# A hybrid decoder layer on eight cores: four more places for weight loads, and GpSimd's broadcasts moved behind the means of x

## The chip, the cores and the metric

The kernel is one program on the 8 cores of one Trainium2 chip. The time is device microseconds of the slowest core. The kernel before takes 949.98 us (median of 3 runs, 949.03 to 950.18).

## The reference

One decoder layer on x of 256 tokens x 2048, in float32. Two token mixers run side by side on the same normed input, their outputs are gated per channel and merged, and a SwiGLU feed-forward follows.

```
xn   = rmsnorm(x, attn_norm_g)
cq, ckv, kr, q_nsa, kc, vc, ks, vs, kw, vw, g_nsa, g_merge = split(xn @ w_in)     # 2048 x 12208
MLA: q = rmsnorm(cq) @ w_uq ; k = rmsnorm(ckv) @ w_uk (+ kr) ; v = rmsnorm(ckv) @ w_uv ; causal attention, 16 heads
NSA: k_c = compress(kc), v_c = compress(vc): blocks of 32 keys, flattened (+ pe), @ w1, gelu, @ w2
     o = g0 * attend(q, k_c, v_c) + g1 * attend(q, ks, vs; chosen blocks) + g2 * attend(q, kw, vw; window)
h    = x + (sig(g_mla) * (o_mla @ w_proj_mla) + sig(g_nsa) * (o_nsa @ w_proj_nsa)) @ w_out
out  = h + (silu(hn @ w_gate) * (hn @ w_up)) @ w_down ,   hn = rmsnorm(h, ffn_norm_g)
```

## The kernel before

**Split of the work.** Four groups of cores take 64 tokens each; the two cores of a group share out the output columns of w_out and w_down. Everything that all tokens need (keys, values, latents) is computed on each core for all 256 tokens. Each core reads some 312 MB, nearly all of it weights, from HBM once.

**Units and loads.** A weight matrix is cut into tiles (512 columns or less, all the rows), a tile into units of one to several chunks of 128 rows. There are 628 units, in one fixed order; a unit's number below is its position in it. Units 0 to 223 multiply x by w_in (phase 0); 224 to 309 are MLA's up-projections woven with the compression MLP (phase 1); 310 on are the output projections with NSA attention, w_out, the feed-forward. One DMA, a load, brings two units (1 MB at most, 8 KB in each partition). There are 334 loads, numbered 0 to 333 in the order of their units. SyncE issues all of them, in this order, on one queue (line 930); before a load it waits (line 928 or 930) until the units that last lay in its place have been used by TensorE. One load that waits holds all behind it.

**Places.** `places` gives every load a place: a stretch of columns of one of the rooms listed in `sc.rooms`, the one whose last occupant comes earliest in the order. A room opens when named steps are done, and with an entry in `sc.room_ends` it takes no load whose last unit is at or past that position. Room 0 (32 KB of each partition) and room 1 (8 KB) are open always, room 5 (12 KB, where x lay) and 8 KB of room 2 once all pieces of x have been used by ScalarE, VectorE and GpSimd (`x_done`), room 5 up to the last unit of the vc tile (`vc_last`, unit 207). Room 6 (8 KB at 56 KB) is open from the start, and ends at the last unit of the first kc tile (`kc_last`, unit 167), as `kc_in` is written there. Behind unit 207, 12 KB of the ring `whi` open too.

**Precision.** For the tiles that need all 256 tokens, ScalarE rounds a unit to its high half (`whi`, line 942), VectorE subtracts (`wlo`, line 1190), up to 6 units ahead of TensorE, which then does three products (lines 1644 to 1646). Tiles for the core's own 64 tokens are plain float32 (line 1654).

**The start.** x comes in 8 pieces. For each, ScalarE and VectorE make `xT_hi` and `xT_lo`, ScalarE the squares, GpSimd the core's own scaled columns `xS` (line 1513). GpSimd's program opens with four broadcasts of vectors over the partitions (line 1503); these rows come in by small DMAs. VectorE reads the vectors in `gains` (lines 1217 to 1223), behind unit 32 or so, and `g_lat` in `lat_scale` (line 1246). Behind unit 16, TensorE sums the squares (`x_sums`, line 1685), having waited for the last squares and for the last piece of `xS`; behind unit 17 it forms the means (`x_means`, line 1690), and GpSimd makes the reciprocal roots (lines 1482 to 1524).

**Compression.** `done_kc` (ScalarE, two tiles, slots 0 and 1) writes `kc_in`; `turn_kc` (TensorE, three groups of columns c, two pairs of groups g) transposes it after `done_vc`; `flat` (GpSimd, line 1609) adds the position vectors and lays the keys out as `fk`, the values as `fv`. `done_uk` (ScalarE) and `done_uv` (VectorE) of the first pair of heads wait for `fv`.

Of the kernel before, what the change touches and what calls it, by code (L numbers as in the profile page):

```python
# [23 lines left out]
P = 128  # L24
# [3 lines left out]
TT = SEQ // P  # L28
# [51 lines left out]
KEYS = 3  # L80
ROOM_KB = (None, 72, 32, 0, 116, 36, 56, 108)
LOAD_UNITS = 2
# [131 lines left out]
def joined(groups):  # L214

    return [u for g in groups for u in g]
# [174 lines left out]
def schedule():  # L391
# [39 lines left out]
    for slot in range(2):  # L431
        t = kv_tile(wide(O_KC + slot * 2 * DK, 2 * DK))
        sc.empty(t, "done_kc", "act", slot=slot)
        if slot == 0:
            kc_last = t.last
    t = kv_tile(wide(O_VC, GROUPS * DV))
# [15 lines left out]
    scaled = sc.add(t.last, 5, Step("lat_scale", ("lat_scaled",), which="q", of=ms))  # L452
    lat_turns.append(sc.fill(t.last, LAT_TURN, "turn_lat_q", "act", [("cq", c) for c in range(RANK // P)], of=scaled))

# [17 lines left out]
    sc.fill_banks = (6, 7, 4, 5)  # L472
    for c in range(3):
        turns = [sc.fill(vc_last, 1 + c, "turn_kc", ("act", "dve")[g // 2], c=c, g=g, of=vc_done) for g in range(0, GROUPS, 2)]
        flats[c] = sc.add(vc_last, FLAT_AT + c, Step("flat", ("flat_made",), which=f"k{c}", of=turns, dead=lat_turns))
    turns = [sc.fill(vc_last, 4, "turn_vc", ("act", "dve")[g // 2], g=g, of=vc_done) for g in range(0, GROUPS, 2)]
# [170 lines left out]
    for n in range(FT):  # L647
        gate = post_tile(4, "h", [("w_ffn_gate", n * N, N)], KD, 2)
        up = post_tile(4, "h", [("w_ffn_up", n * N, N)], KD, 2)
        ff += gate.units + up.units  # L650
        sc.empty(gate, "done_ff_gate", "own", n=n)
        tanh = sc.add(gate.last, 3, Step("ff_tanh", ("ff_tanh",), n=n, of=gate.done, norm=h_norm))
        sc.empty(up, "done_ff_up", "own", n=n, tanh=tanh)
        sc.fill(up.last, 4, "turn_f", "act", [("f", 4 * n + c) for c in range(4)], n=n, of=up.done)
# [10 lines left out]
    for c in range(KD):  # L665
# [6 lines left out]
    sc.attention_after = [t.done for t in kv if t.banks == kv_banks[1]][-1]  # L672
    fk_last = [u for u in cmp_units if u["tile"].lhs == "fk"][-1]
    x_done = [(x_steps[-1], "x_lo"), (x_squares[-1], "x_sq"), (x_steps[-1], "x_own")]
    sc.rooms = [
# [6 lines left out]
        [(2 * UNIT,)],  # L682
        [(UNIT, (sc.x_means, "x_meant"))],
        [(HI_LATE, (mla_uk_last, "used")), (HI_COLS - HI_LATE, (kv_units[-1], "used"))],
    ]

    sc.room_ends = {5: vc_last, 6: kc_last, 7: gate_last}
    sc.finish(first, phase0 + phase1 + phase2 + heads_late(yn) + [u for t in wo for u in t.units] + ff + [u for t in down for u in t.units],
# [15 lines left out]
def build(nc, A, out):  # L704
    sc = schedule()
    LOADS, _, _ = transfers(sc)
    with ExitStack() as ctx:
# [74 lines left out]
        def over(name, shape, dt, kb):  # L782
            return at(name, shape, dt, FIXED + int(kb * KB))
# [27 lines left out]

        kc_in = over("kc_in", [P, TT, GROUPS, 2 * P], F32, 56)
        vc_in = over("vc_in", [P, TT, GROUPS * DV], F32, 44)
# [126 lines left out]
        def _(act):  # L940
# [24 lines left out]
            for s in sc.walk("act"):  # L965
# [45 lines left out]
                elif k == "done_kc":  # L1011
                    act.wait_ge(sem["used"], s.past(s["tile"].last, "used"))
                    for t in range(TT):
                        x = ps[s["tile"].banks[t]][:, 0:2 * DK].rearrange("p (g n) -> p g n", g=2)
                        dst = kc_in[:, t, 2 * s["slot"]:2 * s["slot"] + 2, :]
                        copy(dst[:, :, 0:DK], x, scale=rx[:, t:t + 1])
                        ins = copy(dst[:, :, DK:], x[:, :, 0:2 * P - DK], scale=rx[:, t:t + 1])
# [457 lines left out]
        def _(pool):  # L1475

            def fence():
                nc.gpsimd.drain()  # L1478
# [21 lines left out]

            pool.wait_ge(rows_in, 16 * len(spreads))
            for name, dst, row in spreads:
                nc.gpsimd.partition_broadcast(dst, row, channels=CROWS if name == "biases" else P)
                fence()
            nc.gpsimd.memset(eps[:], EPS).then_inc(rows_spread, 1)
            for s in sc.walk("pool"):
# [8 lines left out]
                elif k == "x_means":  # L1515
# [7 lines left out]
                    fence()  # L1523
                    nc.gpsimd.memset(eps[:], EPS).then_inc(sem["x_rstd"], 1)
                elif k == "lat_ms":
                    pool.wait_ge(sem["lat_ms"], s.past(s, "lat_ms"))
# [95 lines left out]
        def _(pe):  # L1622

            def turn(dst, src):
                rows = src.shape[0]
                return nc.tensor.transpose(dst, src, ident[0:rows, 0:rows])  # L1626
# [35 lines left out]
            for s in sc.walk("pe"):  # L1662
# [16 lines left out]
                elif k == "x_sums":  # L1679

                    pe.wait_ge(sem["x_sq"], s.past(s["squares"], "x_sq"))
                    pe.wait_ge(sem["x_own"], s.past(s["of"], "x_own"))
                    for c in range(KD):
# [34 lines left out]
                elif k == "turn_kc":  # L1718
                    pe.wait_ge(sem["free_act"], s.past(s["of"], "free_act"))
                    c0 = K_COLS[s["c"]]  # L1720
                    for j in range(2):
                        for t in range(TT):
                            ins = turn(fill_two(s)[:, j, t * P:(t + 1) * P], kc_in[:, t, s["g"] + j, c0:c0 + P])
                    ins.then_inc(sem["filled"], 1)
# [193 lines left out]
```

## Time and profile before

| | us |
|---|---|
| median of 3 runs | 949.98 |
| the profiled execution, its own time | 948.96 |
| its span (core 4, the slowest) | 947.2 |
| spans of the 8 cores | 942.6 to 947.2 |
| TensorE busy, matmul | 806.8 (85%) |
| VectorE, ScalarE, GpSimd busy | 273.9, 245.4, 101.0 |
| bytes moved, mean rate | 312.59 MB, 330 GB/s |

The page gives the span in 40 slices. The DMA line stands at 8 or 9 tenths in all of them but the last, TensorE's at 9 for the first 24 slices and at 5 to 7 after. The granted clock is full (9 tenths or more) throughout. The span is 1.8 us shorter than the execution's own time. "DMA share" in a table by stage is the mean busy share of the core's 16 DMA engines in that stretch; over short stretches it is rough, and can come out above 1.

### The profile page before, as it was taken

The numbers are of one execution on the slowest core, as the hardware profiler recorded it, in microseconds if no ns is written. First come the engines' busy times: TensorE is split into PE (matmuls) and PEld (weight loads), VectorE is DVE, ScalarE is ACT, GpSimd is POOL, SyncE is SP. The second block draws the span as 40 slices with busy tenths as digits, with TensorE's granted clock in tenths as the row PEclk, the third lists the DMA queues.
The fourth block names the chain that finished last, engine by engine and source line by source line (L and its number), as shares of the span: only waits on it lengthen the run. The fifth ranks groups of instructions, "written<-read, shape, count | busy, mean of one in ns | idle before, by whom it ended". The sixth has DMA issues, their size and how long they took to land.

```text
span 947.2 us, 10788 instructions; the slowest of 8 cores (942.6 to 947.2 us)
## 1 busy us (share of the span) xinstructions
PE 806.8 (85%) x4186; PEld 433.3 (46%) x4186; DVE 273.9 (29%) x556; ACT 245.4 (26%) x545; POOL 101.0 (11%) x191
## 2 busy tenths in 40 slices
PE   8999999999999999999999999666665666666665
PEld 5766668767766457686455433111111111111111
DVE  6425434443332344644444212111111111011000
ACT  7432242434332334443234211100000000000000
POOL 2300001511000433344000000000000000000000
PEclk9999999999999999999999999999999999999999
DMA  8999899999999999999999999999999999999996
GB/s 267 327 296 331 278 339 339 335 336 342 324 299 343 319 341 340 328 339 339 329 344 346 331 337 346 346 331 344 347 341 334 345 345 343 331 349 345 337 340 227
DMA packets 49978, 312.59 MB, mean 330 GB/s; under 512 B 5700, under 2 KB 5829, under 8 KB 20552
## 3 DMA queue, kind: packets, MB, share of 16 engines
q1 hardware_dynamic: 49696, 311.36, 97.4%
q10 hardware_dynamic: 232, 0.56, 0.3%
q8 instruction: 33, 0.54, 0.2%
q14 instruction: 17, 0.14, 0.0%
HBM read 311.63 MB, written 0.26 MB: 329 GB/s over the span
## 4 chain that ended last, share of the span: by engine, by line
PE 53%; DMA 39%; issue 3%; POOLq 1%; DVE 1%; ACT 1%; POOL 1%; DVEq 0%; SPq 0%; ACTq 0%
PE ps L1654 22%; DMA more_raw<-w_half 20%; DMA raw<-w_half 10%; PE ps L1644 8%; DMA whi_raw<-w_half 7%; PE ps L1646 7%; PE ps L1645 7%; PE ps L1772 3%; PE ps L1626 3%; PE ps L1809 2%; DMA more_raw<-w_shared 2%; POOLq L1478 1%; POOL xS L1513 1%; PE ps L1715 0%; PE ps L1649 0%
## 5 line engine op out<-in xcount | busy, mean ns | idle before, releaser
L1654 PE MATMUL ps<-more_raw,hS 128*64 128x512 f32 x416 | 101.5, 608 | 55.4 <-DMA more_raw<-w_half 53.9
L1644 PE MATMUL ps<-whi,xT_hi 128*128 128x384 f32 (+2 forms) x320 | 118.6, 371 | 4.6 <-DVE wlo L1190 3.5
L1646 PE MATMUL ps<-whi,xT_lo 128*128 128x384 f32 (+2 forms) x320 | 116.0, 362 | 0.0
L942 ACT ACTIVATE tmp<-ps 64x512 f32<-64x512 f32 (+2 forms) x71 | 33.3, 469 | 280.2 <-PE ps L1654 279.7
L1654 PEld LDWEIGHTS ps<-more_raw,hS 128*64 128x64 f32 x416 | 26.8, 137 | 124.7 <-DMA more_raw<-w_half 68.3
L1644 PEld LDWEIGHTS ps<-whi,xT_hi 128*128 128x128 f32 x320 | 60.0, 188 | 24.9 <-issue 10.8
L1654 PE MATMUL ps<-raw,hS 128*64 128x512 f32 x192 | 47.4, 614 | 27.3 <-DMA raw<-w_half 26.0
L1190 DVE TENSOR_TENSOR more_wlo<-more_raw,whi 128x768 fp32r<-128x768 f32 (+2 forms) x48 | 50.4, 1084 | 66.0 <-ACT whi L942 65.7
L1190 DVE TENSOR_TENSOR wlo<-raw,whi 128x1024 fp32r<-128x1024 f32 (+3 forms) x52 | 50.2, 995 | 54.0 <-ACT whi L942 53.9
L1645 PE MATMUL ps<-more_wlo,xT_hi 128*128 128x384 f32 (+2 forms) x176 | 63.0, 358 | 0.0
L1646 PEld LDWEIGHTS ps<-whi,xT_lo 128*128 128x128 f32 x320 | 60.1, 188 | 6.2
L1654 PE MATMUL ps<-raw,xS 128*64 128x512 f32 (+2 forms) x296 | 62.5, 556 | 0.0
L942 ACT ACTIVATE whi<-more_raw 128x768 fp32r<-128x768 f32 (+2 forms) x48 | 42.9, 936 | 59.6 <-DMA more_raw<-w_shared 59.5
L1645 PE MATMUL ps<-wlo,xT_hi 128*128 128x512 f32 (+2 forms) x144 | 52.9, 367 | 0.0
L942 ACT ACTIVATE whi<-raw 128x1024 fp32r<-128x1024 f32 (+3 forms) x52 | 42.8, 853 | 36.0 <-DMA raw<-w_shared 35.1
L1654 PE MATMUL ps<-more_raw,xS 128*64 128x384 f32 (+2 forms) x240 | 48.7, 539 | 0.0
L1454 DVE TENSOR_TENSOR ff_g<-ps,tmp 64x512 f32<-64x512 f32 x11 | 7.5, 683 | 115.5 <-ACT tmp L942 115.5
L1461 DVE TENSOR_TENSOR tmp<-ps,tmp 64x512 f32<-64x512 f32 x11 | 7.5, 683 | 114.0 <-ACT tmp L942 114.0
L1654 PEld LDWEIGHTS ps<-raw,hS 128*64 128x64 f32 x192 | 12.3, 137 | 59.4 <-DMA raw<-w_half 32.8
L1644 PE MATMUL ps<-whi,ckvT_hi 128*128 128x256 f32 x128 | 37.0, 289 | 0.8 <-DVE more_wlo L1190 0.8
L1646 PE MATMUL ps<-whi,ckvT_lo 128*128 128x256 f32 x128 | 35.7, 279 | 0.0
L1654 PE MATMUL ps<-more_raw,fS 128*64 128x512 f32 x100 | 24.1, 602 | 13.4 <-DMA more_raw<-w_half 13.4
(272 smaller groups left out, 1083.5 us busy)
## 6 DMA issues: line engine op xcount, KB each, us to landing
more_raw<-w_half SPq DMA_DIRECT2D x74, 1024.0 KB, 33.1
raw<-w_shared SPq DMA_DIRECT2D x52, 1024.0 KB, 13.8
more_raw<-w_shared SPq DMA_DIRECT2D x45, 1024.0 KB, 15.2
raw<-w_half SPq DMA_DIRECT2D x34, 1024.0 KB, 33.1
more_raw<-w_shared SPq DMA_DIRECT2D x29, 768.0 KB, 12.2
raw<-w_shared SPq DMA_DIRECT2D x24, 768.0 KB, 12.9
whi_raw<-w_half SPq DMA_DIRECT2D x17, 1024.0 KB, 33.4
whi_raw<-w_shared SPq DMA_DIRECT2D x7, 1024.0 KB, 16.5
```

The costliest lines, as they stand in the source:

```text
L942: return nc.scalar.activation(dst, src, ACT.Copy, **kw)
L1190: nc.vector.tensor_tensor(raw_of(u, wlo), raw_of(u, raw), hi_of(u).bitcast(F32), ALU.subtract).then_inc(sem["lo"], 1)
L1454: nc.vector.tensor_tensor(ff_g[:, s["n"] % 2, :], ps[s["tile"].banks[0]][TOP, :], tmp[TOP, s["tmp"], :], ALU.add).then_inc(sem["free_dve"], 1)
L1478: nc.gpsimd.drain()
L1513: nc.gpsimd.tensor_tensor(xS[:, q, :], x_raw[:, q, SEQ:], gcols[:, q].unsqueeze(2).to_broadcast([P, PIECE, OWN]), ALU.mult).then_inc(sem[" ...
L1626: return nc.tensor.transpose(dst, src, ident[0:rows, 0:rows])
L1644: nc.tensor.matmul(dst, x_hi, w_hi, start=first and not (shared and t), stop=False, skip_group_check=shared)
L1645: nc.tensor.matmul(dst, x_hi, w_lo, start=False, stop=False, skip_group_check=shared)
L1646: ins = nc.tensor.matmul(dst, x_lo, w_hi, start=False, stop=last, skip_group_check=shared)
L1654: ins = nc.tensor.matmul(dst, x, w_hi, start=c0 + c < 2, stop=c0 + c >= tile.chunks - 2, skip_group_check=True)
L1772: return nc.tensor.matmul(dst, l, r, skip_group_check=True, **kw)
L1809: return nc.tensor.matmul(dst, l, r, skip_group_check=True, **kw)
```

## The change

Five edits. (1) `kc_in` is cut in two tiles of 4 KB, at 64 KB (over the dead key latents) and 32 KB (over the dead query latents); `done_kc` waits for the transposes of those latents. (2) So room 6 can stay open to unit 207, as room 5 does. (3) Three rooms are added: room 8, 12 KB at 18 KB in the low halves of x, open once unit 207 is used and up to the last unit of the first `fk` tile (262); room 9, 4 KB at 64 KB, open once all kc transposes are done and up to the first `w_ffn_up` tile; room 10, 12 KB at 32 KB in the flattened keys, open behind the last unit that uses `fk` and up to unit 310. `whi` becomes the last room. (4) All three `turn_kc` steps must have been done before the first `flat` writes over `kc_in`. (5) GpSimd's wait for the rows and its four broadcasts move from the head of its program to behind the reciprocal roots of x in `x_means`, and TensorE's wait for `xS` ahead of `x_sums` goes.

```diff
-ROOM_KB = (None, 72, 32, 0, 116, 36, 56, 108)
+ROOM_KB = (None, 72, 32, 0, 116, 36, 56, 108, 18, 64, 32)
...
-        sc.empty(t, "done_kc", "act", slot=slot)
-        if slot == 0:
-            kc_last = t.last
+        kc_done = sc.empty(t, "done_kc", "act", slot=slot)
+        kc_done.about["dead"] = lat_turns[-1:]
...
-    lat_turns.append(sc.fill(t.last, LAT_TURN, "turn_lat_q", "act", [("cq", c) for c in range(RANK // P)], of=scaled))
+    kc_done.about["dead"] = [sc.fill(t.last, LAT_TURN, "turn_lat_q", "act", [("cq", c) for c in range(RANK // P)], of=scaled)]
...
-    for c in range(3):
-        turns = [sc.fill(vc_last, 1 + c, "turn_kc", ("act", "dve")[g // 2], c=c, g=g, of=vc_done) for g in range(0, GROUPS, 2)]
-        flats[c] = sc.add(vc_last, FLAT_AT + c, Step("flat", ("flat_made",), which=f"k{c}", of=turns, dead=lat_turns))
+    kc_turns = [[sc.fill(vc_last, 1 + c, "turn_kc", ("act", "dve")[g // 2], c=c, g=g, of=vc_done) for g in range(0, GROUPS, 2)] for c in range(3)]
+    for c, turns in enumerate(kc_turns):
+        flats[c] = sc.add(vc_last, FLAT_AT + c, Step("flat", ("flat_made",), which=f"k{c}", of=turns, dead=joined(kc_turns)))
...
         [(UNIT, (sc.x_means, "x_meant"))],
+        [(3 * UNIT, (kv_units[-1], "used"))],
+        [(UNIT, *[(t, "filled") for t in joined(kc_turns)])],
+        [(3 * UNIT, (fk_last, "used"))],
         [(HI_LATE, (mla_uk_last, "used")), (HI_COLS - HI_LATE, (kv_units[-1], "used"))],
...
-    sc.room_ends = {5: vc_last, 6: kc_last, 7: gate_last}
+    sc.room_ends = {5: vc_last, 6: vc_last, 7: gate_last, 8: fk_first, 9: up_first, 10: start}
...
-        kc_in = over("kc_in", [P, TT, GROUPS, 2 * P], F32, 56)
+        kc_in = [over(f"kc_in{n}", [P, TT, 2, 2 * P], F32, kb) for n, kb in enumerate((64, 32))]
...
                     act.wait_ge(sem["used"], s.past(s["tile"].last, "used"))
+                    for d in s["dead"]:
+
+                        act.wait_ge(sem["filled"], s.past(d, "filled"))
...
-            pool.wait_ge(rows_in, 16 * len(spreads))
-            for name, dst, row in spreads:
-                nc.gpsimd.partition_broadcast(dst, row, channels=CROWS if name == "biases" else P)
-                fence()
-            nc.gpsimd.memset(eps[:], EPS).then_inc(rows_spread, 1)
             for s in sc.walk("pool"):
...
                     nc.gpsimd.memset(eps[:], EPS).then_inc(sem["x_rstd"], 1)
+
+                    pool.wait_ge(rows_in, 16 * len(spreads))
+                    for name, dst, row in spreads:
+                        nc.gpsimd.partition_broadcast(dst, row, channels=CROWS if name == "biases" else P)
+                        fence()
+                    nc.gpsimd.memset(eps[:], EPS).then_inc(rows_spread, 1)
...
                     pe.wait_ge(sem["x_sq"], s.past(s["squares"], "x_sq"))
-                    pe.wait_ge(sem["x_own"], s.past(s["of"], "x_own"))
```

## Rows read from the trace of the kernel before

**Rows 1.** Spans and mean granted clock of two cores, the slowest and one other.
```profile
core 4: 947.2 us, clock 0.997
...
core 7: 943.7 us, clock 0.995
```

**Rows 2.** By stage, core 4: stretch, its length, busy PE, PEld, DVE, ACT, POOL, clock, DMA share, GB/s.
```profile
50.00:130.00 80.00, 79.41 (x400) 52.59 (x399) 33.38 (x70) 23.98 (x35) 0.73 (x1) 1.00 0.94 307
...
225.00:309.00 84.00, 84.00 (x413) 58.95 (x411) 26.42 (x31) 26.85 (x38) 2.18 (x6) 1.00 0.96 327
309.00:345.00 36.00, 34.85 (x207) 18.71 (x206) 13.77 (x22) 13.85 (x27) 16.08 (x21) 1.00 0.98 327
345.00:567.00 222.00, 218.64 (x1397) 131.24 (x1397) 93.06 (x252) 79.50 (x240) 41.58 (x92) 1.00 1.00 337
567.00:930.00 363.00, 242.76 (x1046) 69.41 (x1042) 42.31 (x68) 32.84 (x67) 0.55 (x1) 1.00 1.00 342
```

**Rows 3.** Timeline of TensorE: start, us, engine, line, operation [idle before <- releaser].
```profile
15.68 0.48 PE L1644 MATMUL ps<-whi,xT_hi 128*128 128x512 f32 x1 [1.06 <-DVE wlo L1190]
...
38.87 2.36 PE L1685 MATMUL ps<-x_sq,ones 128*32 128x320 f32 x32 [1.98 <-POOL xS L1513]
...
73.02 0.47 PE L1644 MATMUL ps<-whi,xT_hi 128*128 128x512 f32 x1 [0.59 <-DVE wlo L1190]
...
107.58 0.66 PE L1626 MATMUL ps<-tables,lat_kv 128*128 128x128 f32 x4
```

**Rows 4.** Timeline of GpSimd, core 4.
```profile
12.76 1.30 POOL L1503 PARTITION_BROADCAST g_lat<-g_rows  x1 [11.44 <-issue]
...
16.61 1.97 POOL L1503 PARTITION_BROADCAST biases<-bias_row  x1 [0.16 <-issue]
...
32.30 6.42 POOL L1513 TENSOR_TENSOR xS<-x_raw,gcols 128x128 f32<-128x128 f32 x8 [13.50 <-issue]
45.03 1.81 POOL L1482 TENSOR_TENSOR rx<-msx,mhalf 128x3 f32<-128x3 f32 x1 [6.31 <-DVE msx L1211]
...
47.96 0.10 POOL L1524 MEMSET eps<- 128x4 f32 x1
104.23 0.73 POOL L1482 TENSOR_TENSOR rs_lat<-ms_lat,mhalf 128x2 f32<-128x2 f32 x1 [56.17 <-DVE ms_lat L1241]
```

**Rows 5.** Timeline of GpSimd, core 1.
```profile
12.98 1.45 POOL L1503 PARTITION_BROADCAST g_lat<-g_rows  x1 [11.66 <-issue]
...
29.99 4.88 POOL L1513 TENSOR_TENSOR xS<-x_raw,gcols 128x128 f32<-128x128 f32 x8 [10.48 <-issue]
```

**Rows 6.** Timeline of SyncE: issue of loads (x2: two, in the time given).
```profile
261.53 1.19 SPq L930 DMA_DIRECT2D raw<-w_shared  x2
...
309.32 0.33 SPq L930 DMA_DIRECT2D more_raw<-w_shared  x1
```

**Rows 7.** Stretches of one microsecond, core 4, columns as in rows 2.
```profile
263.00:264.00 1.00, 1.00 (x7) 0.15 (x3) 0.00 (x0) 0.00 (x0) 0.00 (x0) 1.00 0.00 0
...
312.00:313.00 1.00, 1.00 (x7) 0.32 (x4) 0.47 (x1) 0.00 (x0) 0.36 (x1) 1.00 0.61 172
```

**Rows 8.** From the issue of a load to its landing, in 425 to 450.
```profile
DMA to landing us min/median/max: 10.7/16.7/22.3
```

**Rows 9.** Timelines of GpSimd and ScalarE behind phase 0.
```profile
320.13 4.54 POOL L1609 TENSOR_TENSOR fv<-vc_turned,tables 128x960 f32<-128x960 f32 x2
...
331.38 0.60 ACT L942 ACTIVATE km<-ps 128x512 f32<-128x512 f32 x1 [2.36 <-PE ps L1646]
```

**Rows 10.** Timeline of VectorE.
```profile
69.42 0.31 DVE L1217 SCALAR_TENSOR_TENSOR g_head<-g_head,g_query 128x144 f32<-128x144 f32 x1
...
105.00 1.42 DVE L1246 SCALAR_TENSOR_TENSOR lat_kv<-lat_kv,rs_lat,g_lat 128x512 f32<-128x512 f32 x2 [0.85 <-POOL rs_lat L1482]
```

**Rows 11.** First fence of GpSimd behind the rows' wait, core 4 and core 1: durations ns, start.
```profile
L1478 POOLq DRAIN  x1: 7371/7371/7371, 6.7 to 6.7; - x1
...
L1478 POOLq DRAIN  x1: 4957/4957/4957, 9.5 to 9.5; - x1
```

More of the change, by code:

```diff
@@ L650, in schedule @@
         ff += gate.units + up.units
+        if n == 0:
+            up_first = up.last
         sc.empty(gate, "done_ff_gate", "own", n=n)
@@ L673, in schedule @@
     fk_last = [u for u in cmp_units if u["tile"].lhs == "fk"][-1]
+    fk_first = [u for u in cmp_units if u["tile"].lhs == "fk" and u["last"]][0]
     x_done = [(x_steps[-1], "x_lo"), (x_squares[-1], "x_sq"), (x_steps[-1], "x_own")]
@@ L1012, in _ @@
                     act.wait_ge(sem["used"], s.past(s["tile"].last, "used"))
+                    for d in s["dead"]:
+                        act.wait_ge(sem["filled"], s.past(d, "filled"))
                     for t in range(TT):
                         x = ps[s["tile"].banks[t]][:, 0:2 * DK].rearrange("p (g n) -> p g n", g=2)
-                        dst = kc_in[:, t, 2 * s["slot"]:2 * s["slot"] + 2, :]
+                        dst = kc_in[s["slot"]][:, t, :, :]
                         copy(dst[:, :, 0:DK], x, scale=rx[:, t:t + 1])
@@ L1722, in _ @@
                         for t in range(TT):
-                            ins = turn(fill_two(s)[:, j, t * P:(t + 1) * P], kc_in[:, t, s["g"] + j, c0:c0 + P])
+                            ins = turn(fill_two(s)[:, j, t * P:(t + 1) * P], kc_in[s["g"] // 2][:, t, j, c0:c0 + P])
                     ins.then_inc(sem["filled"], 1)
```

## Prediction

> **What bounds the kernel now.** I read the table by stage first. Two resources are full in turn. From 567 us to the end the DMA share is 1.00 while TensorE works 243 of 363 us: there the weights' transfer sets the time, and the end comes when the last byte has come. From 345 to 567 both are full. Ahead of 345 TensorE is full and the DMA is not: 0.94 in 50 to 130, 0.96 in 225 to 309, 0.98 in 309 to 345 [rows 2]. That is 4.8, 3.4 and 0.7 us without transfer. As the transfer is without a pause from there on, the end moves by as much of this idle time as is taken away, and by nothing else. This is the frame of the sum.
>
> Why does the DMA pause? SyncE has to wait for a place. At 261.53 it issued two loads after a long wait; the DMA was idle in 263 to 264 and came back in the next microsecond, so some 2.5 us lie between an issue and its first bytes [rows 6, 7]. At 309.32, when unit 207 (the last of the vc tile) had been used, load 117 went out, and in 312 to 313 the share is 0.61: the DMA had nearly run dry [rows 6, 7]. So the places that matter are released by TensorE, and ahead of 345 us a microsecond won on TensorE is a microsecond won on the transfer.
>
> Then the waits at the start. TensorE stood 1.98 us ahead of x_sums for GpSimd's xS [rows 3]. GpSimd had been late: its first broadcast started at 12.76 after 11.44 us idle, the last ended at 18.58, and then 13.50 us passed before the first xS at 32.30, with x long there. 
>
> **The change part by part.**
>
> *TensorE's wait for xS goes.* xS is the only releaser named, the squares were there before it, so x_sums starts where unit 16 ends, at 36.9: **2.0 us** earlier on core 4 [rows 3]. The spans speak for it: core 7, which had no such wait, ends at 943.7, core 4 at 947.2 [rows 1]. All that follows on TensorE up to 345 us moves with it, as it is full there [rows 2].
>
> *The broadcasts leave the start.* While they ran, TensorE lost 1.06 us at 15.68 to a late wlo of VectorE [rows 3]. If they slowed VectorE, part comes back; xS will now run in the same stretch and may slow it as well. Bounds: loss of 0.5, gain of 1.1. I take **0.4**, nearer to nothing since the data of the next units limit it too.
>
> *The broadcasts behind x_means.* The roots end at 48.06 [rows 4], 46.1 after the shift. A change of code costs 10.5 to 13.5 us (the four seen [rows 4, 5]), and the four broadcasts 5.8 us (12.76 to 18.58). The vectors are there at 62.4 to 65.4. Who waits: VectorE in gains, at 69.42 before, 67.4 after [rows 10], with the wlo of the next units queued behind it. Margin 2.0 to 5.0 us, so **0**. It is thin: TensorE already waits 0.59 us at 73.02 for the wlo behind gains [rows 3], so each microsecond of lateness there would be lost in full. Then GpSimd changes back, 13.5 us, until 79; its next work is rs_lat at 104.23 before [rows 4], covered by 56 us of idle time.
>
> *SyncE's places of x open with the squares, not with xS.* Three loads go out earlier, in a stretch in which the DMA has others queued, and later gaps are set by releases: **0**.
>
> *kc_in, the new waits of done_kc.* The key latents' transposes run near 107.58 [rows 3], nearly a hundred units ahead of the first kc tile's end; those of the query latents come some 10 units behind unit 123, ahead of the second kc tile (units 172 to 183): **0**.
>
> *Room 6 to unit 207.* Here I followed the planner's rule. Room 6 is taken up again by load 98, and from there each load gets a place freed one load earlier: the units 196 and 197 wait for unit 181 instead of 183, 204 and 205 for 189 instead of 191, the load of 208 for 193 instead of 197. This is 1 MB of look-ahead, 3.1 us of transfer, and it should take away the gaps between 225 and 265. But rooms 5 and 6 both end at 207, so the loads behind it (114 to 117) still wait for units 201, 203, 205 and 207 as before. The DMA gets to its dry spell at 309 sooner and stands there longer. The gain is only that it is surely dry: load 117 goes out at 307.3, its bytes flow at 309.8 with the 2.5 us of above, against about 312.4 now. Of these 2.6 us, 2.0 are the shift already counted: **0.5**. Bounds: 0, and 2.9 (3.4 less 0.5) on top if the planner lands better than my hand.
>
> *Rooms 8 to 10.* At the release of unit 207, two loads (117, 118) go out now, and the next waits for unit 209. With 12 KB more, five go out (118 to 121 fit in whi and room 8): 32 KB instead of 16 KB. The small gaps left between 313 and 345 close. The share there is 0.98 of 36 us, 0.7 us, of which 0.4 is the gap at 312 [rows 2, 7]: **0.4**, bounds 0 to 0.7. Later the DMA has no idle time to take away. It will be only 0.9 us further ahead of TensorE than now, while the shortest time from issue to landing is 10.7 us in 425 to 450 [rows 8], and 2.5 + 3.1 = 5.6 us is what 1 MB needs on an empty queue by the figures above: 5 us of reserve, no new gap.
>
> *The flats wait for all three turn_kc.* The first flat waits for two more pairs of transposes, which TensorE does between units, some 3 to 4 us by their number (16 of 128 columns, and two units). The last flat, over at 324.67, would end at 328.7 at the latest. ScalarE needs it at 331.38 [rows 9]. Cover 2.7 us: **0**.
>
> Sum on core 4: 2.0 + 0.4 + 0.5 + 0.4 = 3.3 us. Its span goes from 947.2 to 943.9, the profiled execution from 948.96 to 945.7. The median of the runs lies 1.0 above that execution: 949.98 - 3.3 = **946.7 us**. Core 7 has had the 2.0 already and would come to 942.8, so core 4's kind stays the slowest.
>
> **The rivals.**
>
> *A: the rooms pay in full.* All 4.1 us of DMA idle time between 225 and 345 goes, with the 2.0 and 0.4: 6.5 us, 943.5 us. For it: the gaps are real and 1 MB is worth 3.1 us. Against it: the four loads ahead of 309 keep their releases. Chance 0.15.
>
> *B: the change of code is paid at the first use.* If GpSimd fetches its code only when an operation has got past its wait, rs_lat pays it, and with it VectorE in lat_scale and TensorE at the transposes of lat_kv, which have 1.2 us to spare (105.00 + 1.42 = 106.42 against 107.58 [rows 3, 10]). On core 4 the fence behind the rows' wait starts at 6.7 and the first broadcast at 12.76: 6.0 us [rows 4, 11]. The stall would be 4.8 us, the net 1.5 us: 951.5 us. Against it: on core 1 the fence starts at 9.5 and the broadcast at 12.98, only 3.5 us later [rows 5, 11]. The rows came 2.8 us later than on core 4, the broadcast 0.2 us, as if the fetch had begun ahead of the wait. Chance 0.10. The Trainium skill (GPSIMD Engine Reference, Instruction dispatch) says that the first call of a freshly loaded kernel pays about 6 us beyond the event-wait, which is this rival; core 4 agrees with its 6.0, core 1 with its 3.5 does not.
>
> *C: slower. The whole 13.5 us are paid at rs_lat.* The way back to elementwise operations was seen only with no wait before it (13.50 us [rows 4]); if all of it begins when ms_lat is there, at about 102, TensorE stands 13.5 - 1.2 = 12.3 us, with core 1's 10.48 [rows 5] 9.3. All the releases move, the DMA goes dry, and the end follows: -3.3 + 10.8 = +7.5, 957.5 us. It decides from 1.2 us of delay at rs_lat, and makes the kernel slower from 4.5. Against it is core 1 again. Chance 0.08.
>
> *D: the 2.0 us do not arrive.* TensorE, freed of xS, next waits for a wlo or the x means, or a core other than those that had the wait sets the time. Then 0.9 from the rooms is left: 949.1 us. For it: the clearest witness is one other core, whose lead could have another cause. Chance 0.12.
>
> **How the numbers follow.** My forecast has 0.55, A 0.15, B 0.10, C 0.08, D 0.12. 0.2%, about what a measurement of this kernel can tell from no change, is 1.9 us: faster is below 948.1, slower above 951.9. The forecast by its bounds goes from 943.5 (2.0 + 1.1 + 3.4) to 948.9 (2.0 - 0.5 - 0.4, the last for vectors that come that late), and all but 0.04 of it is faster; with A, 0.66. B, D and that 0.04 are within, less 0.02 of B that would be above: 0.24. C and that 0.02: 0.10. The range runs from 943.0 to 951.5; C, half of B and the outer end of A are outside.
>
> **What would show it.** In the changed kernel's trace: no wait at line 1685, x_sums starting at 36 to 37; xS made by 27 us; broadcasts between 57 and 65 and a first DVE line 1217 near 67 with no wait for GpSimd; rs_lat near 102, within 1 us of ms_lat (B: 6 later; C: 10 or more). The DMA share in 225 to 265 near 1.00 (room 6), a gap of some 2 us ahead of 310 (my hand-walk right) or none (A); after 310 a share of 1.00. TensorE's first wait for a load as now, near 570. It would be wrong if a code change beside a full DMA queue takes over 16 us, which makes gains late, or if the end is not set by the transfer alone.

## The result, and the profile after

The changed kernel takes **0.9967** times the kernel before (95% interval 0.9958 to 0.9977). With the kernel before at 949.58 us beside it, that is 3.1 us less, about 946.4; the sum had said 3.3. Some cores at times run at a lower clock for a whole run: the ratio leaves such runs out, the plain median of all eleven, 947.3, does not, and the experiments below are compared by the cores that kept their clock. What stands behind the 3.1 us is another matter.

The spans, profiled run (core, span, mean granted clock):

```profile
core 0: 938.9 us, clock 1.000
...
core 4: 944.3 us, clock 0.998
...
core 7: 943.2 us, clock 0.999
```

Core 4, the slowest before and after, gained 2.9 us, core 7 only 0.5 [rows 1]. Core 0, 945.7 before, gained 6.8, which the prediction had for no core.

GpSimd on core 4, timeline, beside [rows 4]:

```profile
4.55 0.40 POOL L1516 TENSOR_TENSOR xS<-x_raw,gcols 128x128 f32<-128x128 f32 x1 [3.24 <-DMA gcols<-gcols]
...
24.62 0.87 POOL L1516 TENSOR_TENSOR xS<-x_raw,gcols 128x128 f32<-128x128 f32 x1 [2.46 <-DMA x_raw<-xT]
42.72 1.81 POOL L1490 TENSOR_TENSOR rx<-msx,mhalf 128x3 f32<-128x3 f32 x1 [17.23 <-DVE msx L1219]
...
54.89 1.30 POOL L1531 PARTITION_BROADCAST g_lat<-g_rows  x1 [9.17 <-issue]
...
58.41 1.86 POOL L1531 PARTITION_BROADCAST biases<-bias_row  x1 [0.16 <-issue]
...
101.92 0.74 POOL L1490 TENSOR_TENSOR rs_lat<-ms_lat,mhalf 128x2 f32<-128x2 f32 x1 [41.42 <-DVE ms_lat L1249]
```

The last xS is there at 25.5 instead of 38.7. No piece waits for anything but x: ahead of the first elementwise work there is no "issue" gap. The change of code to the broadcasts takes 9.17 us here, the vectors are ready at 60.5. The way back leaves no mark: rs_lat waits for ms_lat alone.

VectorE on core 4, the first line of `gains`, the means of the latents, and their scaling, beside [rows 10]; then TensorE, beside [rows 3]:

```profile
67.10 0.31 DVE L1225 SCALAR_TENSOR_TENSOR g_head<-g_head,g_query 128x144 f32<-128x144 f32 x1
...
101.66 0.17 DVE L1249 TENSOR_SCALAR ms_lat<-ms_lat 128x2 f32<-128x2 f32 x1
102.70 1.41 DVE L1254 SCALAR_TENSOR_TENSOR lat_kv<-lat_kv,rs_lat,g_lat 128x512 f32<-128x512 f32 x2 [0.87 <-POOL rs_lat L1490]
```

```profile
11.32 0.47 PE L1653 MATMUL ps<-whi,xT_hi 128*128 128x512 f32 x1 [1.13 <-DVE wlo L1198]
...
33.57 0.50 PE L1653 MATMUL ps<-whi,xT_hi 128*128 128x512 f32 x1 [2.42 <-DVE more_wlo L1198]
...
36.55 2.36 PE L1693 MATMUL ps<-x_sq,ones 128*32 128x320 f32 x32
```

ms_lat ends at 101.83 (101.66 + 0.17) and rs_lat starts at 101.92. x_sums starts without a wait, but on core 4 at 36.55, later than on all the others. There TensorE had stood 2.42 us ahead of 33.57: ScalarE, which makes the high half first, had waited for the load itself until 31.2. The other cores have x_sums at 34.4 to 35.0, core 0 as the earliest:

```profile
17.33 0.47 PE L1653 MATMUL ps<-whi,xT_hi 128*128 128x512 f32 x1 [0.25 <-DVE wlo L1198]
...
34.39 2.36 PE L1693 MATMUL ps<-x_sq,ones 128*32 128x320 f32 x32
```

By stage, core 4 (columns as in [rows 2]):

```profile
50.00:130.00 80.00, 79.41 (x399) 53.83 (x396) 31.51 (x69) 21.74 (x32) 5.73 (x6) 1.00 0.95 311
...
309.00:345.00 36.00, 34.31 (x209) 19.29 (x208) 15.27 (x22) 12.98 (x26) 16.05 (x21) 1.00 0.98 320
```

and the stretch in which the prediction had placed its gap:

```profile
225.00:265.00 40.00, 40.00 (x211) 29.39 (x210) 13.19 (x15) 14.11 (x21) 2.18 (x6) 1.00 0.98 336
265.00:300.00 35.00, 35.00 (x162) 21.93 (x161) 10.96 (x10) 12.11 (x16) 0.00 (x0) 1.00 1.00 345
...
300.00:305.00 5.00, 5.00 (x23) 4.05 (x22) 0.00 (x0) 0.00 (x0) 0.00 (x0) 1.00 0.82 261
305.00:310.00 5.00, 4.65 (x25) 2.58 (x24) 0.44 (x1) 1.86 (x3) 0.00 (x0) 1.00 0.44 159
```

225 to 300 is full but for 0.8 us, and then 0.9 and 2.8 us of transfer are missing ahead of 310 (1.8 to 3.7 us on the eight cores, core 4 the most). SyncE shows why (issues of loads):

```profile
301.51 0.33 SPq L935 DMA_DIRECT2D more_raw<-w_shared  x1
307.11 0.33 SPq L935 DMA_DIRECT2D raw<-w_shared  x1
307.48 0.43 SPq L935 DMA_DIRECT2D more_raw<-w_shared  x1
...
308.43 1.98 SPq L935 DMA_DIRECT2D more_raw<-w_shared  x1
```

It stands from 301.5 to 307.1 for unit 207, and then a handful of loads go out at once. Room 6 had let the queue run ahead, and it waits at the same place.

### The profile page after: what moved, and what is told of

Read it like the earlier page. It is cut to its first block, busy times and chain, and to the rows that moved or that the text cites. A ratio compares the mean times of both kernels' runs of the same rounds, so it can differ in the third digit from the quotient of the medians.

```text
span 944.3 us, 10796 instructions; the slowest of 8 cores (938.9 to 944.3 us)
## 1 busy us (share of the span) xinstructions
PE 805.7 (85%) x4186; PEld 433.1 (46%) x4186; DVE 273.4 (29%) x556; ACT 245.6 (26%) x545; POOL 99.2 (11%) x191
## 4 chain that ended last, share of the span: by engine, by line
PE 54%; DMA 42%; SPq 1%; DVE 1%; ACT 1%; issue 1%; DVEq 0%; ACTq 0%
PE ps L1663 22%; DMA more_raw<-w_half 21%; DMA raw<-w_half 14%; PE ps L1653 8%; PE ps L1655 7%; PE ps L1654 7%; DMA more_raw<-w_shared 4%; PE ps L1780 3%; DMA whi_raw<-w_half 3%; PE ps L1635 3%; PE ps L1817 2%; SPq L935 1%; SPq L922 0%; PE ps L1723 0%; DVE more_wlo L1198 0%
## 5 line engine op out<-in xcount | busy, mean ns | idle before, releaser
L1198 DVE TENSOR_TENSOR more_wlo<-more_raw,whi 128x768 fp32r<-128x768 f32 (+2 forms) x53 | 57.4, 1112 | 70.2 <-ACT whi L947 69.9
L1653 PEld LDWEIGHTS ps<-whi,xT_hi 128*128 128x128 f32 x320 | 60.0, 187 | 25.6 <-issue 10.7
L947 ACT ACTIVATE whi<-more_raw 128x768 fp32r<-128x768 f32 (+2 forms) x53 | 47.7, 939 | 71.3 <-DMA more_raw<-w_shared 66.0
L1663 PE MATMUL ps<-raw,xS 128*64 128x512 f32 (+2 forms) x280 | 58.5, 553 | 0.0
L1198 DVE TENSOR_TENSOR wlo<-raw,whi 128x512 fp32r<-128x512 f32 (+3 forms) x47 | 44.4, 969 | 48.5 <-ACT whi L947 48.4
L1663 PE MATMUL ps<-more_raw,xS 128*64 128x512 f32 (+2 forms) x256 | 52.6, 543 | 0.0
L947 ACT ACTIVATE whi<-raw 128x512 fp32r<-128x512 f32 (+3 forms) x47 | 37.9, 841 | 24.1 <-DMA raw<-w_shared 23.9
L1663 PEld LDWEIGHTS ps<-raw,hS 128*64 128x64 f32 x192 | 12.3, 136 | 60.9 <-DMA raw<-w_half 30.9
L1663 PE MATMUL ps<-more_raw,fS 128*64 128x512 f32 x108 | 27.5, 636 | 13.8 <-DMA more_raw<-w_half 11.6
## 6 DMA issues: line engine op xcount, KB each, us to landing
raw<-w_shared SPq DMA_DIRECT2D x26, 768.0 KB, 13.7
```

What stands on the lines that cost most here:

```text
L947: return nc.scalar.activation(dst, src, ACT.Copy, **kw)
L1198: nc.vector.tensor_tensor(raw_of(u, wlo), raw_of(u, raw), hi_of(u).bitcast(F32), ALU.subtract).then_inc(sem["lo"], 1)
L1653: nc.tensor.matmul(dst, x_hi, w_hi, start=first and not (shared and t), stop=False, skip_group_check=shared)
L1663: ins = nc.tensor.matmul(dst, x, w_hi, start=c0 + c < 2, stop=c0 + c >= tile.chunks - 2, skip_group_check=True)
```

## The experiments

The kernels are set against each other by the spans of neighbouring pairs of cores (0 and 1, 2 and 3, ...) of which both had a mean granted clock of 0.993 or more. The kernel before stood beside them on each chip, with means of 945.56 to 945.99. The first columns give the mean of the pair, its even and its odd core, in us, with the standard error. The last two give what a core moved in 0 to 345 and in 225 to 345 of the profiled execution, in GB/s, as the mean of all eight cores:

| kernel | pairs | mean of the pair | even cores | odd cores | 0 to 345 | 225 to 345 |
|---|---|---|---|---|---|---|
| before | 97 | 945.7 ± 0.1 | 947.4 | 944.0 | 322.4 | 327.4 |
| changed | 39 | 942.4 ± 0.2 | 942.2 | 942.7 | 325.1 | 327.4 |
| e1, edit (5) alone | 16 | 943.8 ± 0.3 | 943.7 | 943.9 | 325.2 | 327.5 |
| e2, edits (1) to (4) alone | 14 | 945.1 ± 0.3 | 947.9 | 942.4 | 322.1 | 327.5 |
| e3, no wait for xS | 27 | 945.7 ± 0.2 | 946.4 | 945.1 | 323.1 | 325.5 |
| room 6 to unit 213 | 16 | 940.6 ± 0.3 | 939.9 | 941.2 | 328.4, 328.5 | 337.1, 336.1 |

The changed kernel's pairs come from its own set of runs, in which the kernel before had one run with spans by core (mean 944.75), so its distance to the others is known to some 0.8 us only. e1, e2, e3 and four pairs of the last row were on one chip together.

In the column "0 to 345", 1 GB/s is worth 1.0 us of transfer (345 us over 338 GB/s, the rate in 345 to 567). These columns come from one execution of each kernel, in which the clock was full up to 320 on all cores but two of e2. They say that edit (5) brings the transfer 2.9 us ahead, the places of the changed kernel bring it nothing, with edit (5) or without it.

**e1: the broadcasts' move alone.** The kernel before with edit (5):

```diff
-            pool.wait_ge(rows_in, 16 * len(spreads))
-            for name, dst, row in spreads:
...
                     nc.gpsimd.memset(eps[:], EPS).then_inc(sem["x_rstd"], 1)
+                    pool.wait_ge(rows_in, 16 * len(spreads))
+                    for name, dst, row in spreads:
...
-                    pe.wait_ge(sem["x_own"], s.past(s["of"], "x_own"))
```

> The kernel before with edit (5) alone: the broadcasts stand behind the means of x, TensorE's wait for xS ahead of x_sums is gone; kc_in, the rooms and the flats are as before. Theory S (the start pays all of it: the transfer's lead is won in the first 40 us and carried to the end, the rooms are worth nothing): 3.1 us less than the kernel before, about 946.5 us, the whole of the change's gain. Theory P (the prediction's sum): 2.4 us of the 3.3 come from here, 947.2 us. Theory R (the rooms pay most): 948.5 or more. In the trace under S and P: the gap of the DMA in 263 to 264 and the dry spell behind 309 are both still there, each some 2 to 3 us earlier.

Measured: 1.8 us less on the mean of a pair (945.6 to 943.8 on that chip), 3.6 on the even cores, which set the time of the kernel before, nothing on the odd ones. x_sums starts at 34.3 to 35.3 on all eight cores. The gap in 225 to 265 has shrunk by itself: 0.8 to 1.6 us are missing on cores 0 to 3, against 1.6 to 3.6 on the cores of the kernel before. Ahead of 310 core 0 lacks 0.4 us of transfer (10 x 0.04), where the changed kernel lacks 2.4 on the same core. The lines are core 0's:

```profile
225.00:265.00 40.00, 40.00 (x210) 29.39 (x210) 12.54 (x14) 13.47 (x20) 0.59 (x2) 1.00 0.98 322
300.00:310.00 10.00, 9.65 (x49) 6.21 (x49) 0.97 (x2) 2.57 (x5) 1.45 (x2) 1.00 0.96 307
```

So more than half of the gain is here, as theories S and P both had it, and of the transfer's lead at 345 all of it, as S had it. That the two gaps would stay as they were, only earlier, was wrong: they shrank.

**e2: the places alone.** The changed kernel with the broadcasts back at the head and the wait for xS back.

```diff
-                    pool.wait_ge(rows_in, 16 * len(spreads))
-                    for name, dst, row in spreads:
...
+            pool.wait_ge(rows_in, 16 * len(spreads))
+            for name, dst, row in spreads:
...
             for s in sc.walk("pool"):
...
+                    pe.wait_ge(sem["x_own"], s.past(s["of"], "x_own"))
```

> The changed kernel with edit (5) undone: the broadcasts stand at the head of GpSimd's program and TensorE waits for xS ahead of x_sums, as before; edits (1) to (4), the places and kc_in, stay. Theory S: no change against the kernel before, 949.6 us within 0.5; the DMA's idle time in 225 to 265 is gone, and comes back as a longer dry spell ahead of 312. Theory P: 0.9 us less, 948.7. Theory R: 2 us less or more, 947.5 or below.

Measured: 0.5 ± 0.3 us less on the mean of a pair, none of it on the even cores. Against e1 the other way round, the changed kernel has 1.4 us less than e1 (0.6 if the chips differ by 0.8). So by the ends the places are worth 0.5 to 1.4 us, not 2 or more (R), and not clearly more than nothing. By the bytes they are worth nothing: 322.1 GB/s up to 345 against 322.4, and in 225 to 345, where they were to act, 327.5 against 327.4. What room 6 wins ahead of 300 is lost again ahead of 310. That is theory S, with a longer dry spell as it said; P's 0.9 is not borne out.

The dry spell on core 0, which here lies behind 310, and behind it a share near 1.00:

```profile
305.00:310.00 5.00, 5.00 (x23) 4.05 (x22) 0.00 (x0) 0.00 (x0) 0.00 (x0) 1.00 0.80 282
310.00:315.00 5.00, 4.65 (x25) 2.44 (x23) 0.62 (x1) 1.86 (x3) 0.00 (x0) 1.00 0.25 75
```

It comes late because this core lost time at the start. TensorE waited 2.74 us for xS, its granted clock then stood at 0.50 from 40 to 42 (1.2 GHz instead of 2.4), and x_sums took 3.71 us instead of 2.36. TensorE's timeline, then the stretch from 40 to 41 (columns as in [rows 2]):

```profile
40.03 3.71 PE L1693 MATMUL ps<-x_sq,ones 128*32 128x320 f32 x32 [2.74 <-POOL xS L1521]
```

```profile
40.00:41.00 1.00, 0.96 (x8) 0.45 (x12) 0.00 (x0) 0.00 (x0) 0.00 (x0) 0.50 1.12 295
```

Core 6 of this run shows the same (a wait of 2.76 us, then 3.51 us), the kernel before does not, after waits of up to 2.02 us. So on some runs the wait for xS costs more than its own length; how often is not known, as only one execution of each kernel has a trace.

**e3: only TensorE's wait goes.**

```diff
                     pe.wait_ge(sem["x_sq"], s.past(s["squares"], "x_sq"))
-                    pe.wait_ge(sem["x_own"], s.past(s["of"], "x_own"))
```

> The kernel before without TensorE's wait for xS ahead of x_sums, and nothing else: the broadcasts stay at the head of GpSimd's program. It tells the wait from the broadcasts' place. Theory P: the wait is 2.0 us of the gain, 947.6 us. Theory S in its stronger form (the broadcasts slow VectorE in 12 to 19 us, and that is most of the gain, on cores that had little of the wait as well): 1.0 us less or nothing, 948.6 to 949.6, with TensorE's waits for xT_lo and wlo in 12 to 20 as before.

Measured: the mean of a pair does not move (0.1 ± 0.2 up). The even cores win 1.0, the odd ones lose 1.3. x_sums did start earlier, on average at 37.15 instead of 38.80 on the even cores and 35.9 instead of 37.0 on the odd ones; the transfer is 0.7 us ahead at 345, and nothing of that arrives on the mean. What stayed is seen on core 2, whose clock was full, in TensorE's timeline:

```profile
12.08 0.47 PE L1644 MATMUL ps<-whi,xT_hi 128*128 128x512 f32 x1 [1.32 <-DVE wlo L1190]
15.61 0.47 PE L1644 MATMUL ps<-whi,xT_hi 128*128 128x512 f32 x1 [0.51 <-DVE wlo L1190]
20.13 0.47 PE L1644 MATMUL ps<-whi,xT_hi 128*128 128x512 f32 x1 [1.50 <-DVE wlo L1190]
```

That is 3.3 us; in e1 the same core has one wait of 1.23 there, and 0.87 at 32.35 for a late load's low half. The kernel before has the same three on core 4, with 2.94 us in all, the middle one in [rows 3]:

```profile
11.61 0.47 PE L1644 MATMUL ps<-whi,xT_hi 128*128 128x512 f32 x1 [0.73 <-DVE wlo L1190]
...
19.87 0.47 PE L1644 MATMUL ps<-whi,xT_hi 128*128 128x512 f32 x1 [1.15 <-DVE wlo L1190]
```

VectorE's line for xT_lo tells why (durations in ns: shortest, median, longest); core 4 of the kernel before, then core 0 of e1:

```profile
L1206 DVE SCALAR_TENSOR_TENSOR xT_lo<-x_raw,gcols,xT_hi x16: 472/476/1944, 5.1 to 26.6; 128x256 fp32r<-128x256 f32 x16
```

```profile
L1206 DVE SCALAR_TENSOR_TENSOR xT_lo<-x_raw,gcols,xT_hi x16: 476/482/486, 5.9 to 26.3; 128x256 fp32r<-128x256 f32 x16
```

In the kernel before, on core 4, the slow ones lie just under the broadcasts, as VectorE's timeline shows:

```profile
14.52 2.33 DVE L1190 TENSOR_TENSOR wlo<-raw,whi 128x512 fp32r<-128x512 f32 x2
16.78 2.34 DVE L1206 SCALAR_TENSOR_TENSOR xT_lo<-x_raw,gcols,xT_hi 128x256 fp32r<-128x256 f32 x2
```

The biases' broadcast runs from 16.61 to 18.58 [rows 4]. Two xT_lo take 0.87 us without a broadcast beside them and took 2.34: the first started beneath the broadcast and ended 0.1 us behind it. The Trainium skill (SBUF — State Buffer, Who interferes with whom) says that a VectorE instruction with two inputs from SBUF contends with a GpSimd instruction that reads SBUF. The Trainium skill (SBUF — State Buffer, Summary: rules for kernel authors) says that the second of the two to issue is then blocked until the first finishes. The trace agrees, with 1944 ns beside a broadcast of 1.97 us. GpSimd's short elementwise xS in the same stretch left no such mark: no xT_lo took over 489 ns on any core of e1.

So from e3 to e1, with the wait gone in both, the broadcasts' leaving brings x_sums from 36.5 to 34.8 on average, the transfer 2.1 us ahead at 345, and 1.9 us (± 0.4) at the end. Their leaving does one more thing: xS is ready earlier, and the places of x open with it. SyncE issued the load behind them at 38.82 on core 4 of the kernel before, at 31.39 on core 0 of e1. But the DMA was full in 30 to 50 either way (0.97 to 1.03 in each 5 us on core 4, 0.95 to 1.03 on core 0 of e1), and the next loads that wait for TensorE go out 13.0 us behind x_sums in each case: at 51.90 and 47.87 on these two cores, and at 48.68 on core 3 of e3, where the load of x's places had gone out at 32.06 already. So the earlier places are not where the 1.9 us come from.

**Room 6 up to unit 213.** The loads behind room 6's end wait for units 201 to 207. One more tenant of room 6 moves these waits one load back. The flat of the values writes there first, and gets a wait:

```diff
-    flats["v"] = sc.add(vc_last, FLAT_AT + 4, Step("flat", ("flat_made",), which="v", of=turns, dead=turns))
+    flats["v"] = sc.add(vc_last, FLAT_AT + 4, Step("flat", ("flat_made",), which="v", of=turns, dead=turns, clear=phase0[213]))
...
-    sc.room_ends = {5: vc_last, 6: vc_last, 7: gate_last, 8: fk_first, 9: up_first, 10: start}
+    sc.room_ends = {5: vc_last, 6: phase0[214], 7: gate_last, 8: fk_first, 9: up_first, 10: start}
...
                     if which == "v":
+                        pool.wait_ge(sem["used"], s.past(s["clear"], "used"))
```

> The changed kernel with one place more across the narrow spot at 307 us: room 6 stays open up to unit 213 instead of 207, and the flat of the values, which writes over it, waits until unit 213 has been used. By the planner's rule the load of units 212 and 213 then waits for unit 197 instead of 201, the next three for 201, 203 and 205 instead of 203, 205 and 207. Theory N (the rooms' gain is held at 307 by the loads that wait for unit 207): the dry spell in 300 to 310 shrinks by some 3 us, the transfer's lead over the kernel before stays at 5 us or so behind 310, and the time falls by 2 to 3 us against the changed kernel, to about 944.7. Theory M (the transfer's lead is no lead of the end: something else, such as TensorE or the memory's rate, takes it back): the dry spell shrinks, and the time stays at 947.3 within 0.5.

Four pairs had a mean of 940.4 (± 0.6). The next five are repeats, two of them of the changed kernel beside it.

> The changed kernel once more, beside the others of this set, so that they can be set against it on the same chip. Expected by every theory: 947.3 us, 2.3 to 3.3 less than the kernel before.

> The kernel with room 6 open up to unit 213 once more, since its first look had too few undisturbed cores: there the mean of a pair of cores (0 and 1, 2 and 3, ...) was 940.4 us (4 pairs), against 942.4 for the changed kernel (38 pairs) and 945.6 for the kernel before (37 pairs). Theory N (loads that wait for unit 207 held back the rooms' gain): the mean of a pair 1.5 to 2.5 us below the changed kernel's, the time near 945.3. Theory M (the lead is taken back behind 345 us): within 0.5 us of the changed kernel.

> The kernel with room 6 open up to unit 213, beside the kernel before on another chip. Theory N: the mean of a pair of undisturbed cores near 940.4 us, some 5 below the kernel before (945.7) and 2 below the changed kernel (942.4), the time near 945. Theory M: 942.4 and 947.3.

> The changed kernel beside the kernel with the longer room 6, as the first try of this comparison had no undisturbed cores. By every theory 947.3 us, the mean of a pair of undisturbed cores 942.4.

> The kernel with room 6 open up to unit 213, against the changed kernel on the same chip. Theory N: mean of a pair of undisturbed cores 940.4 us, the time 945. Theory M: 942.4 and 947.3, within 0.5.

Of these five only e5 had a pair that counts (942.6, the changed kernel). Where both cores of a pair had a granted clock of 0.96 to 0.97, the changed kernel had 960.4 ± 0.2 and this one 960.1 ± 0.2, so that there the longer room 6 shows no clear gain; why is not shown.

> The kernel with room 6 open up to unit 213 a last time, for the time of the whole chip, which the tries so far could not give. Theory N: 0.9948 times the kernel before (4.9 us less, 945). Theory M: 0.9967 (3.1 less), as the changed kernel.

Twelve more pairs have 940.6 ± 0.3, against 945.8 ± 0.2 for the kernel before on that chip. All sixteen: 940.6 ± 0.3, 5.2 below the kernel before and 1.9 below the changed kernel (1.1 if the chips differ by 0.8). Core 4 of the last run, beside the changed kernel's rows above:

```profile
225.00:300.00 75.00, 75.00 (x369) 51.05 (x368) 23.50 (x24) 25.69 (x36) 0.88 (x3) 1.00 1.00 335
300.00:305.00 5.00, 5.00 (x23) 4.04 (x22) 0.00 (x0) 0.00 (x0) 0.00 (x0) 1.00 0.98 341
305.00:310.00 5.00, 4.65 (x28) 2.34 (x26) 0.69 (x1) 2.08 (x4) 0.00 (x0) 1.00 0.96 318
310.00:345.00 35.00, 35.00 (x224) 20.83 (x224) 15.28 (x22) 13.92 (x34) 21.15 (x23) 1.00 0.99 334
```

The dry spell went from 3.7 us to 0.3, and with it went TensorE's waits in 310 to 345 (35.00 busy of 35; the changed kernel has 34.31 of 36 from 309 on). In the traces of both chips the cores moved 336 to 337 GB/s in 225 to 345 instead of 327, which is 3.3 us of transfer (120 x 9.2 / 337). Theory N holds, at its lower end: the loads held by unit 207 had kept the rooms' gain. For the whole chip the time stays open: in none of this kernel's runs did all eight cores keep their clock.

**e7: without rooms 8 to 10.**

```diff
-        [(3 * UNIT, (kv_units[-1], "used"))],
-        [(UNIT, *[(t, "filled") for t in joined(kc_turns)])],
-        [(3 * UNIT, (fk_last, "used"))],
...
-    sc.room_ends = {5: vc_last, 6: vc_last, 7: gate_last, 8: fk_first, 9: up_first, 10: start}
+    sc.room_ends = {5: vc_last, 6: vc_last, 7: gate_last}
```

> The changed kernel without rooms 8, 9 and 10: room 6's longer life, the cut kc_in and the moved broadcasts stay. It tells what the three late rooms are worth beside room 6. Theory P (the prediction's terms): 0.4 us more than the changed kernel, 947.7. Theory Q (room 6 alone brings nothing, as the lead it wins is spent at 307 us, and what the places are worth comes from rooms 8 to 10 behind unit 207, which let five loads out there instead of two): all of the places' gain goes, the mean of a pair of cores comes to that of the kernel with the moved broadcasts alone, 943.8, some 1.3 us more than the changed kernel, the time to 948.5; the DMA share of 310 to 345 is below 0.97 on most cores.

Two pairs, 943.7 ± 1.0: between the two theories, so the end decides nothing. The trace says more: its cores 0 to 5, whose clock was full up to 320, moved 325.3 GB/s up to 345 and 327.3 in 225 to 345, as the changed kernel did (325.1 and 327.4). Rooms 8 to 10 brought the transfer nothing either.

**e9: a change of code without cover.** The changed kernel with the biases' broadcast once more, between the wait for ms_lat and rs_lat:

```diff
                     pool.wait_ge(sem["lat_ms"], s.past(s, "lat_ms"))
+                    if s["which"] == "kv":
+                        name, dst, row = spreads[-1]
+                        nc.gpsimd.partition_broadcast(dst, row, channels=CROWS if name == "biases" else P)
+                        fence()
```

> The changed kernel with one needless broadcast more (the biases once again, 1.9 us) between the wait for ms_lat and rs_lat, so that GpSimd changes its code twice where no idle time of its own covers the way back. 
GpSimd, then TensorE, on core 0:

```profile
104.54 1.86 POOL L1538 PARTITION_BROADCAST biases<-bias_row  x1 [43.41 <-DVE ms_lat L1249]
119.98 0.73 POOL L1490 TENSOR_TENSOR rs_lat<-ms_lat,mhalf 128x2 f32<-128x2 f32 x1 [13.59 <-issue]
```

```profile
122.22 1.12 PE L1639 MATMUL ps<-tables,lat_kv 128*128 128x128 f32 x4 [13.81 <-DVE lat_kv L1254]
```

ms_lat ended at 104.45 there (104.28 + 0.17), and the broadcast started 0.1 us later. That alone shows no early fetch, as the operation before it was a broadcast too, but for a memset that follows broadcasts without a gap. The witness is rs_lat of the changed kernel: its last call had been a broadcast, and rs_lat, elementwise, started 0.1 us behind ms_lat after 41.42 us of wait, so the change had been made inside the wait. Here the way back had nothing to hide behind and took 13.59 us (13.0 to 13.7 on the eight cores), and TensorE stood 13.8 us for it. The median of this kernel was 8.9 us above that of the kernel before beside it, so some 12 above the changed one; this is rough, as no core kept its clock in either. Theory F holds, G falls.

## Why the prediction was right, and where it was not

Forecast: 946.7 and 3.3 us less; measured 3.1. The total is right and its parts are not. Edit (5) was given 2.4 and brought the transfer 2.9 us ahead; the places were given 0.9 and brought it nothing. That the two misses nearly cancel is luck.

- **"The end moves by as much of this idle time as is taken away, and by nothing else."** The frame held in direction only. Edit (5) alone took away 2.9 us up to 345 and moved the end by 1.8; from the changed kernel to the one with the longer room 6 it is 3.5 us (328.5 against 325.1 GB/s) and 1.9 at the end, from the kernel before to that one 6.2 and 5.2. Where the rest goes is open.
- **"TensorE's wait for xS goes: 2.0 us."** The wait went, x_sums started at 36.55 on core 4 (36 to 37 was said), and would have started earlier but for the 2.42 us that TensorE stood for a late load. But the step from there, that a microsecond won on TensorE is one won on the transfer, failed for this wait. e3 took the wait away alone: no change on the mean of a pair, 1.0 on the even cores. The witness that I chose, core 7 without the wait and 3.5 us ahead, is one of the odd cores, which in the kernel before ended 3.4 us ahead of the even ones as a whole. Core 5 in the same trace had a wait of 1.65 us and ended at 943.3, ahead of core 7:

```profile
37.46 2.36 PE L1685 MATMUL ps<-x_sq,ones 128*32 128x320 f32 x32 [1.65 <-POOL xS L1513]
```

- **"The broadcasts leave the start: 0.4, bounds -0.5 and 1.1."** This is the term of the sum that was mis-sized. It measured 1.9 us from e3 to e1, outside its bounds. The bound had been read from one wait of 1.06 us; core 4 had three such waits in the same trace, 2.94 us together, and core 2 of e3 3.3 us. The row that gives the price was on VectorE, 476 ns against 1944 for the same operation, and I had looked at TensorE's waits alone. That xS in that stretch might slow VectorE as well was wrong. That "the data of the next units limit it too" was right: with the broadcasts gone TensorE waits 0.2 to 2.4 us near 32 for a load's low half on most cores.
- **Together** edit (5) was given 2.4 us, and e1 measured 1.8 on the mean of a pair and 3.6 on the even cores.
- **"Vectors ready at 62.4 to 65.4, cost 0."** The cost was right: ready at 60.5, and `gains` at 67.10 with no wait for GpSimd. The change took 9.17 us, less than the lowest of the four seen before (9.1 to 10.7 on the eight cores).
- **The way back covered by 56 us.** Right. Rival B and C fell: rs_lat started 0.1 us behind ms_lat, and e9 shows what the way back costs without cover, 13.8 us on TensorE, near C's 12.3. The Trainium skill (GPSIMD Engine Reference, Instruction dispatch) has about 6 us for the first call of a freshly loaded kernel beyond the event-wait. Here it was 0.1 us behind a wait of 41 us and 13.59 us behind none, and the measurements decide.
- **"Room 6: 0.5."** The walk through the waits was right: little gap left in 225 to 265, a longer one ahead of 310 (3.7 us on core 4, some 2 was said). The 0.5 drawn from it was not. It set 309.8, an issue plus 2.5 us, against 312.4, read from the share in 312 to 313; with the same 2.5 us the kernel before has 309.32 + 2.5 = 311.8, and all of the 2.0 us between is the shift already counted. That leaves 0, which is what the bytes show. Rival A fell with it, and the kernel with the longer room 6 showed that its condition was the right one: with the four loads no longer held, the 4.1 us that A spoke of shrink to 0.7 (5 x 0.02 + 5 x 0.04 + 35 x 0.01), and the mean of a pair falls by a further 1.9.
- **"Rooms 8 to 10: 0.4."** e7, without them, moved as much up to 345 as the changed kernel, so this term too measured 0. The share of 1.00 behind 310 did not come on core 4 (0.98 from 309 on), as TensorE still waited there for late loads.
- **Rival D** (the 2.0 do not arrive, 949.1) was right in its first half. What it left out was that the broadcasts' own term would take their place, and its 0.9 from the rooms did not come.
- "TensorE's first wait for a load as now, near 570": the first behind 520 is at 591.58, and in the kernel before at 590.61. The place was misread, that it does not move was nearly right.

Open: why in e3 the odd cores lost what the even ones won, and why only 1.8 of the 2.9 us by which e1's transfer is ahead at 345 (x_sums: 3.1, from 37.9 to 34.8 on average) reach the end.

## What to carry to other kernels

A wait names the one who came last, not what it is worth: take it away alone before you count on it, and look at the durations of the same operation inside and outside a stretch, for a slowed engine shows in its longest against its median, where no wait points to it. Where the transfer sets the end, compare the bytes moved up to the stage in which it becomes full: all cores give that number, and here it told apart what the ends could not.
## What was not expected

- In the kernel before the even cores ended 3.4 us behind the odd ones on average, and behind them on every chip (by 2.9 to 5.1); with the broadcasts gone from the start the two are level (942.2 and 942.7). The later xS is only part of it, as without the wait for xS (e3) 1.3 us of it stay.
